# Neighbourhood bias added by TensorE from a table in DRAM, and three reorderings, in a fused two-model kernel

### What does this kernel compute?

```python
def na_bias(rpb, in_win, dr_idx, dc_idx):
    b = rpb.astype(jnp.float32)[:, dr_idx[:, None, :, None], dc_idx[None, :, None, :]]
    return jnp.where(in_win[None, None, :, None, :], b, -jnp.inf)

def na_latent(q, k, v, k_ctx, v_ctx, bias, row_idx):
    ...
    s_win = jnp.einsum('bhrwd,bhrjud->bhrwju', qg, kg).astype(jnp.float32) * SCALE + bias[None]
    s_win = s_win.reshape(b, h, rows, GRID_W, kh * GRID_W)
    s_ctx = jnp.einsum('bhrwd,bhld->bhrwl', qg, k_ctx).astype(jnp.float32) * SCALE
    p = jax.nn.softmax(jnp.concatenate([s_win, s_ctx], axis=-1), axis=-1).astype(v.dtype)
    ...
        # in each layer l of the second stack
        mod = silu_c @ w_mod[l] + b_mod[l]
        mod_c = silu_cc @ w_mod[l] + b_mod[l]
```

### What was edited?

The bias, which the host laid out fully (2 x 128 x 8 x 384), becomes the raw table; the kernel reads windows of it with 64 partitions x 6 rows x 64 elements to a DMA, 32 DMAs instead of 4 for each layer, so that the partitions lie in reversed order. TensorE puts the bias into PSUM by a product with a `flip` matrix (128x128 by 128x256) ahead of each unit's scores, and VectorE's addition goes. In steps 4, 5 and 6 of attention one turn each (4, 5, 6) is done, turns 4 and 5 now behind the step's chunk and values; ScalarE copies a turn out and splits its weight chunk (`hi_until`) before the next exponentials, not after. One `yield` of `head_norm` goes. Modulation chunks of layer 1 are dealt anew (`mod1_in` 6 to 4, `mod1_mla2` and `mod1_mla8` 1 to 2, `out1` 4 to 0, `mod1_norm` 4 to 8), and some `hi_until` bounds and the second `uq` chunk move.

```diff
--- before.py
+++ after.py
@@ -42,7 +42,7 @@
        ("log_dt", SSM_J), ("b_mod", 96), ("c", 16)]
 ROW = [("subln", 128), ("lq1", 64), ("lk1", 64), ("lq2", 64), ("lk2", 64), ("q_gain_0", 64), ("k_gain_0", 64),
        ("q_gain_1", 64), ("k_gain_1", 64)]
-CON = [("ident", 128), ("colmask", 64), ("cos_a", 16), ("sin_a", 16),
+CON = [("ident", 128), ("flip", 128), ("colmask", 64), ("cos_a", 16), ("sin_a", 16),
        ("cos_d", 64), ("sin_d", 64), ("cos_x", 64), ("sin_x", 64), ("modsum", 48), ("count", 16)]
 
 
@@ -69,7 +69,8 @@
         c[:, CCOL[name][0]:CCOL[name][1]] = np.asarray(a, f).reshape(P, -1)
 
     put("ident", np.eye(P))
-    w, u = np.arange(P)[:, None] % 64, np.arange(64)[None, :]
+    put("flip", np.kron(np.eye(2), np.eye(64)[::-1]))
+    w, u = 63 - np.arange(P)[:, None] % 64, np.arange(64)[None, :]
     start = np.clip(w - 8, 0, 48)
     put("colmask", np.where((u >= start) & (u < start + 16), 0.0, NEG))
 
@@ -127,10 +128,6 @@
             out[g % 2, :, g // 2, at:at + 16] = a[g]
         return out.reshape(P, SSM_J * P)
 
-    q, j, u = (np.arange(n) for n in (P, 6, 64))
-    row, col = (5 - q // 64)[:, None, None] + j[None, :, None], RPB_C // 2 + u[None, None, :] - (q % 64)[:, None, None]
-    near = np.asarray(x["na_rpb_2"])[:, :, row, np.clip(col, 0, RPB_C - 1)].transpose(0, 2, 1, 3, 4)
-
     return {
         "vecs": np.ascontiguousarray(np.concatenate([v[n] for n, _ in VEC], 1)),
         "rows": np.concatenate([np.asarray(r[n], f).reshape(1, -1) for n, _ in ROW], 1),
@@ -139,7 +136,7 @@
         "c_re": blocks(np.asarray(x["l1_c_re"]).transpose(0, 2, 1)),
         "c_im": blocks(np.asarray(x["l1_c_im"]).transpose(0, 2, 1)),
         "x": np.asarray(x["x"]).reshape(SEQ, D), "ctx": np.asarray(x["ctx_2"]).reshape(SEQ, D),
-        "rpb": np.ascontiguousarray(near).reshape(2, P, NAH, 6 * 64),
+        "rpb": np.asarray(x["na_rpb_2"]).reshape(-1),
         "post": np.stack([np.asarray(x[n]) for n in ("l0_mix_post", "l0_ffn_post", "l1_mix_post", "l1_ffn_post",
                                                      "final_norm_2")]),
         **{n: np.asarray(x[n]) for n in WEIGHTS},
@@ -231,7 +228,7 @@
     plan.gemm("out0", a["l0_w_out"], [512] * 2, halves=2)
     plan.modulation("mod0_norm", 0, w_mod[0], 4)
     plan.ffn("ffn0", a["l0_w_gate"], a["l0_w_up"], a["l0_w_down"])
-    plan.modulation("mod1_in", 1, w_mod[1], 6)
+    plan.modulation("mod1_in", 1, w_mod[1], 4)
     plan.gemm("in1", a["l1_w_in"], [512, 192])
     plan.modulation("mod1_lat", 1, w_mod[1], 3)
     each = {n: (1, w_mod[1]) for n in range(3)}
@@ -239,9 +236,9 @@
     plan.gemm("ukv", a["l1_w_ukv"], [512] * 3, modulated=each)
     plan.modulation("mod1_rope", 1, w_mod[1], 3)
     for u in range(2 * MH):
-        plan.modulation(f"mod1_mla{u}", 1, w_mod[1], 1 if u in (2, 8) else 2)
-    plan.gemm("out1", a["l1_w_out"], [512] * 2, pair=0, k_groups=[range(2, KD), range(0, 2)], modulated={0: each[0]})
-    plan.modulation("mod1_norm", 1, w_mod[1], 4)
+        plan.modulation(f"mod1_mla{u}", 1, w_mod[1], 2)
+    plan.gemm("out1", a["l1_w_out"], [512] * 2, pair=0, k_groups=[range(2, KD), range(0, 2)])
+    plan.modulation("mod1_norm", 1, w_mod[1], 8)
     assert plan.mod_taken == [48, 48]
     plan.ffn("ffn1", a["l1_w_gate"], a["l1_w_up"], a["l1_w_down"])
     for s, l in ((CTX, 0), (XS, 0), (CTX, 1), (XS, 1)):
@@ -276,7 +273,7 @@
     EARLY = [*AHEAD, "mix_x1"]
 
     STEPS, PRELUDE, LEAD = NAH + GQH, 5, 2
-    FAR_TURNS = {5: (4, 5), 6: (6,)}
+    FAR_TURNS = {4: 4, 5: 5, 6: 6}
 
     ATTN = {"mla": 2 * MH, "c0": 2 * (NAH + GQH), "x0": 2 * (NAH + GQH), "x1": 2 * (NAH + GQH)}
     unit_at, n_units = {}, 0
@@ -965,7 +962,7 @@
             nc.scalar.activation(uT1, ut_bank[:, :].rearrange("p (a b) -> p a b", a=2), ACT.Copy).then_inc(ssm_uev, 1)
             latent_root(1)
             tail("in1")
-            hi_until(plan.tiles["uq"][2][2][0][0] + 1)
+            hi_until(plan.tiles["uq"][1][2][0][0] + 1)
             evac_latent(1)
             act.wait_ge(c_in, 32)
             nc.scalar.activation(cz[1], cz[1], ACT.Copy, scale=-1.0).then_inc(c_neg, 1)
@@ -1034,7 +1031,7 @@
             hi_until(plan.first["out1"] + RING - 1)
             act.wait_ge(y_skip, 1)
             nc.scalar.activation(zv, yv, ACT.Gelu_apprx_tanh).then_inc(z_gelu, 1)
-            hi_until(plan.tiles["out1"][1][2][2][0] + 1)
+            hi_until(plan.first["out1"] + RING)
             act.wait_ge(z_glu, 1)
             for c in range(SSM_T):
                 nc.scalar.activation(yv[:, 256 * c:256 * c + 256], scratch[:, 256 * c:256 * c + 256], ACT.Sigmoid,
@@ -1068,7 +1065,11 @@
 
             def load_bias(l, heads):
 
-                act.dma_start(bias[:, heads, :, :].rearrange("p h d u -> p h (d u)"), a["rpb"][l, :, heads, :]).then_inc(bias_in, 16)
+                for h in heads:
+                    for half, dr in ((0, 5), (1, 4)):
+                        at = (l * NAH + h) * RPB_R * RPB_C + dr * RPB_C + RPB_C // 2 - 63
+                        src = bass.AP(a["rpb"].tensor, at, [[1, 64], [RPB_C, 6], [1, 64]])
+                        act.dma_start(bias[64 * half:64 * half + 64, h, :, :], src).then_inc(bias_in, 16)
 
             def evac_in(name, s):
 
@@ -1128,14 +1129,12 @@
                         nc.scalar.activation(pT2[:, e, 0:keys // P, (i % 2) * P:(i % 2) * P + P],
                                              unit_bank(u)[:, 0:keys].rearrange("p (a b) -> p a b", b=P), ACT.Copy)\
                           .then_inc(at_ev, 1)
-                    if i == 6:
-                        evac_qk(name, s, 6, 7)
+                    if i in FAR_TURNS:
+                        evac_qk(name, s, FAR_TURNS[i], FAR_TURNS[i] + 1)
+                    hi_until(tiles[5] + LEAD + i + RING)
                     if i + 1 < STEPS:
                         exps(2 * i + 2)
                         exps(2 * i + 3)
-                    if i == 5:
-                        evac_qk(name, s, 4, 6)
-                    hi_until(tiles[5] + LEAD + i + RING)
                 act.wait_ge(evac, plan.tile_no[f"in_{name}"] + 9)
                 for t in range(TT):
                     nc.scalar.activation(gates[:, t, :], gates[:, t, :], ACT.Sigmoid).then_inc(gate_sig, 1)
@@ -1150,7 +1149,7 @@
                          lambda: hi_until(plan.end(f"o_{name}") + RING))
                 if name != "x1":
                     act.wait_ge(xt_split, split_at[f"m_{name}"] + 4)
-                ffn(f"ffn_{name}", sg2, [lambda h=h: load_bias(("c0", "x0").index(name), slice(h, h + 2)) for h in range(0, NAH, 2)]
+                ffn(f"ffn_{name}", sg2, [lambda h=h: load_bias(("c0", "x0").index(name), (h, h + 1)) for h in range(0, NAH, 2)]
                     if name != "x1" else [], ahead)
                 tail(f"ffn_{name}")
 
@@ -1805,8 +1804,6 @@
                         step(v.tensor_tensor(x2, x2, c, ALU.mult))
                         settle()
                         step(v.tensor_tensor(x1, x1, ta, ALU.subtract))
-                        if t == 0:
-                            yield
                         step(v.tensor_tensor(x2, x2, tb, ALU.add))
                         settle()
                     for g in range(GKV):
@@ -1854,7 +1851,7 @@
                     if name == "x1" and what == 0:
                         dve.wait_ge(qt_tr, qt_at["c1"] + 3)
                     if s == XS and what == 4:
-                        dve.wait_ge(bias_in, 16 * NAH // 2 * (l + 1))
+                        dve.wait_ge(bias_in, 16 * 2 * NAH * (l + 1))
                         table = bias.rearrange("p h d u -> p (h d) u")
                         v.tensor_tensor(table, table, spread(C_("colmask").unsqueeze(1), NAH * 6, 64), ALU.add).then_inc(bias_set, 1)
                     take(job, i, put)
@@ -1875,14 +1872,6 @@
                 def top(u):
                     g = u0 + u
                     dve.wait_ge(at_sc, g + 1)
-                    if s == XS and u < 2 * NAH:
-                        i, e = divmod(u, 2)
-                        if u == 0:
-                            dve.wait_ge(bias_set, l + 1)
-                        own = unit_bank(u)[:, 0:SEQ]
-                        near = bias[:, 2 * (i // 2) + e, 2 - 2 * (i % 2):6 - 2 * (i % 2), :].rearrange("p a b -> p (a b)")
-                        step(v.tensor_tensor(own, own, near, ALU.add))
-                        settle()
                     v.tensor_reduce(nmax[:, g % 4:g % 4 + 1], unit_bank(u)[:, 0:keys], AX_X, ALU.max, negate=True)\
                      .then_inc(at_max, 1)
 
@@ -2345,9 +2334,9 @@
 
             x_ready("lat1", 1)
             latent_chunk("uq", 0)
+            latent_chunk("uq", 1)
             latent_turn(1)
             drive(1)
-            latent_chunk("uq", 1)
             pe.wait_ge(evac, plan.tile_no["uq"] + 1)
             latent_chunk("uq", 2)
             drive(2)
@@ -2430,7 +2419,6 @@
             for part in range(3):
                 pe.wait_ge(at_y, (2 * part + 2, MH)[part == 2])
```

(23 more changed lines are left out.)

### Where does the old version spend its time?

How to read it: one execution, slowest core, us unless ns; L and a number is a source line. 1 busy time by engine, 2 the same in 40 slices (tenths; PEclk the granted TensorE clock), 3 DMA queues, 4 the chain that set the end, 5 groups by cost and what they waited for, 6 DMA issues and landing times.

```text
span 1953.6 us, 28180 instructions
## 1 busy us (share of the span) xinstructions
PE 1862.2 (95%) x9518; PEld 1489.5 (76%) x9518; DVE 732.8 (38%) x1323; ACT 934.7 (48%) x1464; POOL 1358.8 (70%) x780
## 2 busy tenths in 40 slices
PE   7987999989899999999999999999999899999997
PEld 6665788776678888777888887778888787778886
DVE  2276433257421125445111456451113546451112
ACT  5454544353454455554444546644445446644442
POOL 5504999650488878766988795468886885569883
PEclk9999999999999999999999999999999999999999
DMA  7757666567776654534766453346664453246561
GB/s 262 239 181 254 196 196 196 172 200 251 241 232 193 193 172 152 161 122 127 218 201 193 151 183 99 96 140 198 203 190 151 151 162 108 87 140 194 185 189 66
DMA packets 245560, 344.24 MB, mean 176 GB/s; under 512 B 20704, under 2 KB 140384, under 8 KB 245472
## 3 DMA queue, kind: packets, MB, share of 16 engines
q1 hardware_dynamic: 243328, 337.06, 54.2%
q10 hardware_dynamic: 2144, 6.03, 1.0%
HBM read 341.96 MB, written 1.05 MB: 176 GB/s over the span
## 4 chain that ended last, share of the span: by engine, by line
PE 86%; DVE 7%; ACT 3%; DMA 2%; issue 1%; POOL 1%; SPq 0%; ACTq 0%; DVEq 0%
PE bank L1994 24%; PE bank L1996 24%; PE bank L1995 24%; PE bank L2065 3%; PE bank L2530 2%; PE bank L2557 2%; PE bank L2540 2%; PE bank L2044 1%; PE bank L2076 1%; PE bank L2233 1%; DVE xl L1189 1%; DVE xh L1187 1%; ACT wh L671 1%; PE bank L2313 1%; DMA raw<-in_w_mod 1%
## 5 line engine op out<-in xcount | busy, mean ns | idle before, releaser
L647 POOL TENSOR_TENSOR wl<-raw,wh 128x1024 fp32r<-128x1024 f32 x300 | 732.7, 2458 | 88.7 <-ACT wh L809 77.8
L1994 PE MATMUL bank<-wh,xh 128*128 128x512 f32 (+2 forms) x1746 | 692.7, 397 | 16.7 <-POOL wl L633 8.9
L1996 PE MATMUL bank<-wl,xh 128*128 128x512 f32 (+2 forms) x1746 | 674.0, 386 | 0.0
L1995 PE MATMUL bank<-wh,xl 128*128 128x512 f32 (+2 forms) x1746 | 673.6, 386 | 0.0
L632 POOL TENSOR_TENSOR wl<-raw,wh 128x512 fp32r<-128x512 f32 (+2 forms) x238 | 325.4, 1367 | 479.7 <-ACT wh L671 438.5
L809 ACT ACTIVATE wh<-raw 128x1024 fp32r<-128x1024 f32 x270 | 286.5, 1062 | 439.5 <-PE bank L1996 429.0
L1994 PEld LDWEIGHTS bank<-wh,xh 128*128 128x128 f32 x1746 | 330.1, 189 | 93.0 <-issue 25.7
L1996 PEld LDWEIGHTS bank<-wl,xh 128*128 128x128 f32 x1746 | 329.8, 189 | 67.7
L1995 PEld LDWEIGHTS bank<-wh,xl 128*128 128x128 f32 x1746 | 330.7, 189 | 61.8 <-issue 1.4
L671 ACT ACTIVATE wh<-raw 128x1024 fp32r<-128x1024 f32 (+2 forms) x268 | 274.9, 1050 | 207.1 <-PE bank L1996 140.4
L633 POOL TENSOR_TENSOR wl<-raw,wh 128x512 fp32r<-128x512 f32 (+2 forms) x238 | 317.7, 1335 | 0.0
(11 more groups left out here) (316 smaller groups left out, 1679.2 us busy)
## 6 DMA issues: line engine op xcount, KB each, us to landing
raw<-in_w_ffn_in SPq DMA_DIRECT2D x264, 256.0 KB, 2.9
raw<-in_w_in SPq DMA_DIRECT2D x224, 256.0 KB, 2.9
raw<-in_w_mod SPq DMA_DIRECT2D x192, 256.0 KB, 3.7
raw<-in_w_ffn_out SPq DMA_DIRECT2D x132, 256.0 KB, 2.9
raw<-in_l_w_gate SPq DMA_DIRECT2D x88, 256.0 KB, 3.6
raw<-in_l_w_up SPq DMA_DIRECT2D x88, 256.0 KB, 4.3
raw<-in_l_w_down SPq DMA_DIRECT2D x88, 256.0 KB, 2.9
raw<-in_l_w_in SPq DMA_DIRECT2D x48, 256.0 KB, 4.4
```

The source lines that it names most:

```text
L647: nc.gpsimd.tensor_tensor(wl[:, s, :], raw[:, s, :], words(wh)[:, s, :], ALU.subtract)\
L1994: mm(dst, x_hi, w_hi, start=first, stop=False, skip_group_check=True)
L1995: mm(dst, x_lo, w_hi, start=False, stop=False, skip_group_check=True)
L1996: return mm(dst, x_hi, w_lo, start=False, stop=last, skip_group_check=True)
```

### How fast was the old version?

| | before |
|---|---|
| time, median of 3 (lowest to highest) | 1955.45 us (1953.71 to 1960.71) |
| the profiled execution: time, span | 1955.45 us, 1953.6 us |
| TensorE (PE) busy | 1862.2 us, 95% |
| GpSimd (POOL) busy | 1358.8 us, 70% |
| ScalarE (ACT) busy | 934.7 us, 48% |
| VectorE (DVE) busy | 732.8 us, 38% |
| chain that ended last | PE 86%, DVE 7%, ACT 3%, DMA 2% |
| mean granted TensorE clock | 0.981 |

### What was expected?

The prediction took TensorE to bound the attention, so that its added work is paid in full. Flips 7, change-overs 1, ScalarE's order 7 and a removed wait -2 gave +13 us: 1968 us, range 1959 to 1981.

### Did it help?

Run time went up by 1.4%.

The change made the kernel slower: 1983.02 us (median of 6 runs, 1981.19 to 1985.52) against 1954.94 us before (median of 6), a ratio of 1.0139 with a 95% interval of 1.0126 to 1.0153, about 28 us. The profiled execution after took 1980.34 us with a span of 1978.5 us, 24.9 us longer than the one before.

A forecast was written before the change was run, and what follows sets the result against it.

The forecast's parts named there:

- change-overs between kinds of product: On TensorE in x0 and x1, switching between full-height and half-height weights may add 1 to 2 us; the sum takes 1.
- What bounds the attention: In x0's attention TensorE is the limit, waiting 1.8 us in all between 1140 and 1260 us; added work is paid in full.
- The price of a flip product: On TensorE in x0 and x1, 32 added products, 16 in each, at 0.22 us each: 7 us.
- The wait on VectorE: In x0 and x1 the removed yield brings rotated rows a step earlier; the 1.1 us wait may go: -2 us.
- The scattered bias loads: The bias DMAs fall into stages where weights are already ahead, so they cost zero.
- ScalarE's order: Attention steps 4 and 5: copy and weight split before the exponential cost about 1 us a step, 6 to 8 over six.
- The chunks moved in layer 1: Moving modulation chunks adds no work, so it counts zero, plus or minus 3 us.

### Why was the prediction wrong?

The prediction gave 1968 us, 13 us slower: 7 us for the bias products, 7 us for ScalarE's new order, 1 for change-overs between kinds of product, -2 for a wait that goes, and nothing for the chunks moved in layer 1. The direction held; the size was 28 us. The main cause of the outcome is that TensorE, 95% busy, got more work and more waits in three places: 16 us in the attention of x0 and x1, 4 us in that of c0, and 8 us in layer 1. Three terms failed: a flip product was priced at 0.22 us and costs 0.43, the chunks moved in layer 1 were put at nothing and cost 8 us, and the new order cost 8 us where the sum had 7 less 2.

**What bounds the attention: right.** TensorE has next to no slack there, so added products are paid in full. With every flip product made twice, the two blocks grew by 13.1 and 13.2 us, against 6.2 and 6.3 us with single ones.

**The price of a flip product: wrong by half.** The step took a timeline line with a count of x2 and a distance of 0.43 us to the next for two products, 0.22 us each. It is one product: the trace holds two records for each plain fp32 product (64 for 32 flip products, 320 for 160 scores). Doubling the products costs 6.9 us more for 16, 0.43 us each, 13.9 us for 32, not 7. The Trainium skill, "FP8 and Floating Point Precision", section "TensorE Precision Notes", says that true FP32 takes four passes through the array; the trace agrees: 0.43 us for 256 columns is 1.68 ns a column, the rounded products' 0.23 us for 512 is 0.45 ns, a factor of 3.7.

**The wait on VectorE: right that it goes, but not by the yield alone.** TensorE waited 1.1 us for rotated rows in each of x0 and x1, and the prediction gave the end of this wait, -2 us, to the removed yield. With the bias part alone (flip products in place of VectorE's additions, scattered loads, and all else as before, the yield still there) the kernel took 1965.67 us in 12 executions, and that wait is gone too. Two things act there, and no run parts them: VectorE makes no additions, and TensorE makes flip products before it needs the rows. The bias part alone therefore makes the two blocks 12.4 us longer: 13.9 for the products, less about 2 for the wait, and under 1 for change-overs. With the order and the yield changed alone, a new wait on VectorE of 1.4 us took the place of the old one.

**The scattered bias loads: right to count them at zero.** Read by four DMAs a layer in place of 16, the kernel with the flip products had the same attention blocks (6.2 and 6.2 us longer). The Trainium skill, "DMA: Bandwidth & Descriptors", section "Why small descriptors are slow (HBM only)", names a fixed cost for each packet; the trace agrees: on the queue that carries the bias 13792 packets took 1.8% of the 16 DMA engines' span, where before 2144 took 1.0% for the same 6.03 MB. TensorE's stretches from layer 1 on agree to 0.5 us with either kind of load.

**ScalarE's order: mechanism right, the term too small, and the parts overlap.** In steps 4 and 5 the copy of a turn and a weight split stand ahead of the exponential, and TensorE waits for it: 1.46 us a step in c0, 1.24 us in x0 and x1 with the order changed alone. The prediction's own terms, 2.4 us on ScalarE against 1.2 us of scores, give these 1.2 us for x0 and x1 before flips are counted. Alone the order costs 4.3, 4.3 and 4.4 us in c0, x0 and x1. Together with the flip products it costs less: x0 and x1 are 16.3 us longer after the whole change, where the bias part and the order alone make 12.4 + 8.7 = 21.1 us. TensorE's waits in x0 show where the difference went: 5.0 us with the order alone, 1.7 us after the whole change, 0.4 us a step of it in steps 4 and 5. The flip products fill the time in which TensorE waited for exponentials; how much of the wait on VectorE, 1.4 us alone and 0.2 after, went with the additions was not tested apart. That leaves 4.3 us in c0 and 3.9 us in x0 and x1 for the order, 8.2 us. In c0 TensorE's waits grew by 3.4 of the 4.3 us; the rest, about 1 us a block, is no wait and was not followed further.

**The chunks moved in layer 1: wrong.** The prediction held that moving chunks adds no work and so costs nothing, give or take 3 us. No work was added, and layer 1 became 8.1 us longer, by two waits. First, with one uq chunk fewer split ahead, the third chunk's split stood on ScalarE behind a copy that waits for TensorE: ScalarE stood 6.03 us in front of the copy and made the split behind it, and TensorE waited 4.1 us for the split, then ran at a granted clock of 0.50 (1.2 GHz) for some six us, which cost about 2.7 us more. With this alone layer 1 grew by 4.9 us. Second, eight modulation chunks now stand in a row and the ring of buffers holds six: the last two chunks' loads went out only when TensorE had begun on the first, and TensorE, after 2.80 us for six chunks, waited 7.1 us for these two, where before it had waited 3.6 us for VectorE. With this deal alone layer 1 grew by 4.4 us. The medians of these two runs alone could not be told from before; the stretches of the trace can, since code that is the same there agrees to about 2 us.

**The sum with the sizes found:** 12.4 us for the bias part, 8.2 for the order, 8.1 for layer 1 make 28.7 us in these stretches. In four other stretches, which the change leaves nearly alone, the trace is shorter by about 1 us each, which brings it to the 24.9 us between the two profiled spans; the medians differ by 28.1 us. As the parts overlap, the split goes by the order of counting: added last, to a kernel with all the rest, the bias part lengthens x0 and x1 by 7.5 us and not by 12.4. That this is close to the 7 us forecast for the products is luck. Why single executions of one kernel spread by up to 20 us stays open.

### What carries over to other kernels?

Before a duration is multiplied by a count, compare the count of records with the number of operations in the program: here an fp32 product is two records, and to miss that halved one of the two largest terms. A reordering that adds no work still has a price where a step that others need now stands behind a wait (the split behind ScalarE's wait of 6.03 us here). Look for such steps, and for a run of fillers longer than the ring of buffers that feeds it (eight chunks and six buffers here, a wait of 7.1 us). Where one part adds work to the bottleneck and another makes it wait in the same steps, the two do not add up; the work fills the wait (16.3 us together, 21.1 us as the sum of both alone).

### What was not expected of the hardware?

A wait of 4.1 us on TensorE was followed by some six us at half its clock (0.50 from 438 to 444 us), so in the uq part the wait cost some 2.7 us more than its length. And one program's times differed by up to 20 us between executions (1960.28 to 1979.99 us), while the length of its attention blocks in two traces agreed to 0.1 us: for parts of 2 to 6 us the stretch of a trace said more than the median.
